# The 256 highest indexer scores of each row: from a bitwise search for the 256th score to eight at a time with max and match_replace

## The diff under test

The search for the 256th score is replaced by 32 pairs of instructions for each tile. `max` finds the eight highest values of each row of `index`, and `match_replace` overwrites these eight in `index` with -3e38; after 32 pairs the 256 highest are overwritten. The four pairs of a round stand where the four steps stood. `make_penalty` becomes one comparison with -1.5e38. The room that the ranks shared with the sample's queries and the wait of ScalarE that guarded it go too. In every place where the kernel calls it, the round `i` is a plain number, so the two `memset` lines under `if not isinstance(i, int)` are not emitted.

```diff
@@ -8,7 +8,6 @@
 F32R = mybir.dt.float32r
 F16 = mybir.dt.float16
 BF16 = mybir.dt.bfloat16
-I32 = mybir.dt.int32
 ALU = mybir.AluOpType
 ACT = mybir.ActivationFunctionType
 AX = mybir.AxisListType
@@ -38,6 +37,7 @@
 TOPK = 256
 SCALE = HD ** -0.5
 FAR = 1e30
+TAKEN = -3e38
 
 
 ROWS = {}
@@ -1907,9 +1907,8 @@
 
     q = room(256).rearrange("p (h q) -> p h q", h=2)
     q_s = room(128)
-    queries_room = room(1536)
-    qi = queries_room[:, 0:1024].rearrange("p (h q) -> p h q", h=8)
-    qi_s = queries_room[:, 1024:1536].rearrange("p (b q) -> p b q", b=4)
+    qi = room(1024).rearrange("p (h q) -> p h q", h=8)
+    qi_s = room(512).rearrange("p (b q) -> p b q", b=4)
     small = room(128)
     probs = room(LS)
     on = room(1024).rearrange("p (s c) -> p s c", s=2)
@@ -1934,11 +1933,9 @@
     probs_c = second[:, 4 * T + NPT * 128:4 * T + NPT * 128 + LS]
     assert 4 * T + NPT * 128 + LS <= 8 * T
     relu = probs[:, 0:2048].rearrange("p (s k) -> p s k", s=4)
-    low, inv, lam_rows = small[:, 0:2], small[:, 8:16], small[:, 24:25]
+    low, inv, best, lam_rows = small[:, 0:2], small[:, 8:16], small[:, 16:24], small[:, 24:25]
     total = small[:, 32:48].rearrange("p (s c) -> p s c", s=2)
     top = small[:, 48:50]
-    counted, sign, wanted, bound = (small[:, n:n + 1] for n in range(52, 56))
-    bound_bits, too_high = bound.bitcast(I32), small[:, 56:57].bitcast(I32)
     PT_BANK, TURN_BANK, OUT_BANK = 5, 4, 7
     mix = room(128)
     idle = m.om[:, 5:6]
@@ -1957,7 +1954,7 @@
 
     prompt_family, sample_family = Family("o", (0, 1)), Family("os", (0,))
     turned, moved = nc.alloc_semaphore("probs_turned"), nc.alloc_semaphore("probs_moved")
-    tested = nc.alloc_semaphore("bound_tested")
+    topk = nc.alloc_semaphore("topk_steps")
     rows_loaded = [nc.alloc_semaphore(f"cache_rows_loaded{n}") for n in range(2)]
     v_loaded = [nc.alloc_semaphore(f"cache_values_loaded{n}") for n in range(2)]
     fresh = nc.alloc_semaphore("cache_fresh")
@@ -2007,7 +2004,7 @@
     class Queries:
         pass
 
-    counts = {"turned": 0, "index": 0, "out": 0, "tested": 0}
+    counts = {"turned": 0, "index": 0, "out": 0}
 
     def count_on(name, n):
         counts[name] += n
@@ -2050,10 +2047,6 @@
         t.base = count_on("index", len(t.pieces))
         t.number = qt - 2
         return t
-
-    def ranks_of(t):
-
-        return (queries_room if t.sample else spare)[:, 0:LS // 2].bitcast(F16)[:, 0:t.nk]
 
     def flat(ap):
         return ap.rearrange("p a t -> p (a t)")
@@ -2361,51 +2354,26 @@
             nc.vector.memset(index[0:64, t.nk - 64:t.nk], -FAR).then_inc(corner, 1)
             dve.wait_ge(corner, t.number + 1)
 
-    EACH = 4
-
-    def tested_by(dve, op):
-
-        counts["tested"] += 1
-        op.then_inc(tested, 1)
-        dve.wait_ge(tested, counts["tested"])
-
-    def count_above(dve, t, than, op):
-
-        tested_by(dve, nc.vector.tensor_scalar(ranks_of(t), index[:, 0:t.nk], than, 0.0, op, ALU.add,
-                                               accum_out=counted))
-
-    def select(dve, t, steps):
-
-        for n in steps:
-            if n == 0:
-                count_above(dve, t, 0.0, ALU.is_ge)
-                tested_by(dve, nc.vector.tensor_scalar(sign, counted, TOPK - 0.5, None, ALU.is_ge))
-                nc.vector.tensor_scalar(wanted, sign, 2.0 * TOPK - 1 - t.nk, t.nk - TOPK + 1.0, ALU.mult, ALU.add)
-                nc.vector.memset(bound, 2.0)
-                tested_by(dve, nc.vector.tensor_scalar(sign, sign, 2.0, -1.0, ALU.mult, ALU.add))
-                tested_by(dve, nc.vector.tensor_scalar(index[:, 0:t.nk], index[:, 0:t.nk], sign, None, ALU.mult))
-                continue
-            bit = 1 << (31 - n)
-            count_above(dve, t, bound, ALU.is_ge)
-            tested_by(dve, nc.vector.tensor_scalar(too_high, counted, wanted, float(bit), ALU.is_lt, ALU.mult))
-            tested_by(dve, nc.vector.scalar_tensor_tensor(out=bound_bits, in0=too_high, scalar=bit >> 1, in1=bound_bits,
-                                                          op0=ALU.bitwise_xor, op1=ALU.bitwise_xor))
+    EACH = TOPK // 8 // 8
+
+    def select(dve, t, done, i, steps):
+
+        for k in steps:
+            at = i * (2 * EACH) + (done + 2 * k)
+            nc.vector.max(best, index[:, 0:t.nk]).then_inc(topk, 1)
+            dve.wait_ge(topk, at + 1)
+            if not isinstance(i, int):
+
+                nc.vector.memset(small[:, 122:123], 0.0)
+            nc.vector.match_replace(index[:, 0:t.nk], best, index[:, 0:t.nk], TAKEN).then_inc(topk, 1)
+            dve.wait_ge(topk, at + 2)
+            if not isinstance(i, int):
+                nc.vector.memset(small[:, 123:124], 0.0)
 
     def make_penalty(dve, t):
 
-        x, rank = index[:, 0:t.nk], ranks_of(t)
-        nc.vector.tensor_scalar(x, x, sign, None, ALU.mult)
-        tested_by(dve, nc.vector.tensor_tensor(bound, bound, sign, ALU.mult))
-        count_above(dve, t, bound, ALU.is_gt)
-        nc.vector.tensor_scalar(counted, counted, -1.0, float(TOPK), ALU.mult, ALU.add)
-        tested_by(dve, nc.vector.tensor_scalar(rank, x, bound, None, ALU.is_equal))
-        tested_by(dve, nc.vector.tensor_tensor_scan(rank, rank, rank, 0.0, ALU.add, ALU.max))
-        tested_by(dve, nc.vector.tensor_scalar(rank, rank, counted, None, ALU.is_gt))
-        tested_by(dve, nc.vector.scalar_tensor_tensor(out=rank, in0=x, scalar=bound, in1=rank, op0=ALU.is_le,
-                                                      op1=ALU.mult))
-        tested_by(dve, nc.vector.scalar_tensor_tensor(out=rank, in0=x, scalar=bound, in1=rank, op0=ALU.is_lt,
-                                                      op1=ALU.max))
-        nc.vector.tensor_scalar(penalty[:, 0:t.nk], rank, -FAR, None, ALU.mult).then_inc(selected, 1)
+        nc.vector.tensor_scalar(penalty[:, 0:t.nk], index[:, 0:t.nk], TAKEN / 2, -FAR, ALU.is_gt, ALU.mult)\
+            .then_inc(selected, 1)
         dve.wait_ge(selected, t.number + 1)
 
 
@@ -2427,6 +2395,12 @@
     sample_d = queries(NQ, "D")
     runs.append(("cache", [sample_d]))
     sample_index = runs[-3][0]
+    for n, t in enumerate(x for _, run in runs for x in run):
+        t.done = 0
+    for t, run in runs:
+        for x in run:
+            if x.topk:
+                x.done = (x.topk.number * 8 + (4 if x.kind == "C" else 0)) * 2 * EACH
 
     def each_round(engine, run, body):
 
@@ -2469,7 +2443,6 @@
                     turn_cache_scalar(act, None, 0, cache_d[2], "D")
                 elif before:
                     if before.sample:
-                        act.wait_ge(selected, before.number)
                         turn_cache_scalar(act, None, 0, cache_index[2], "I")
                     index_scalar(act, before)
                 if run[0].load:
@@ -2516,18 +2489,17 @@
                 def body(t, i, after):
 
 
-                    first = EACH * (i + (4 if t.kind == "C" else 0))
-                    steps = range(first, first + (EACH if t.topk else 0))
+                    steps = range(EACH if t.topk else 0)
                     early = steps[:-1] if len(t.f.units) > 1 else steps[:2]
                     for h in t.f.units[1:]:
                         maximum(dve, t, i, h)
                     if t.sample and after:
                         maximum(dve, *after, 0)
-                    select(dve, t.topk, early)
+                    select(dve, t.topk, t.done, i, early)
                     if after and not t.sample:
                         maximum(dve, *after, 0)
                     normalise(dve, t, i)
-                    select(dve, t.topk, steps[len(early):])
+                    select(dve, t.topk, t.done, i, steps[len(early):])
 
                 for t in each_round(dve, run, body):
                     pass
```

## What the kernel has to compute

```python
def dsa_attention(q, k, v, q_idx, k_idx, w_idx, q_pos):
    n_sel = min(TOPK_MAX, L // 4)          # 256
    ...
        score = jnp.einsum('bqhd,bsd->bqhs', qib, k_idx).astype(jnp.float32) * IDX_DIM ** -0.5
        index = jnp.einsum('bqhs,bqh->bqs', jax.nn.relu(score), wb.astype(jnp.float32)) * IDX_HEADS ** -0.5
        allowed = (k_pos[None, :] // CHUNK) <= (pb[:, None] // CHUNK)
        index = jnp.where(allowed[None], index, -jnp.inf)
        top_val, top_idx = lax.top_k(index, n_sel)
        ks = gather(k, top_idx)
        vs = gather(v, top_idx)
        ...
        p = jax.nn.softmax(s, axis=-1)
        o = jnp.einsum('bqkgs,bqskd->bqkgd', p.astype(v.dtype), vs)
```

## Baseline

| what | value |
|---|---|
| median of three executions | 4019.67 us (4016.99 to 4022.91) |
| the profiled execution, its own time | 4016.99 us |
| span in the profile | 4015.2 us |
| PE (matmul) busy | 3484.3 us (87%) |
| DVE busy | 1923.4 us (48%) |
| ACT busy | 890.8 us (22%) |
| DVE group of line 2374 (the counts), all widths | 265.4 us, x231 |

### One profiled run, no edit

One profiled execution on the slowest core, in us unless ns is written; L12 is line 12 of the kernel. 1 busy time (PEld: TensorE's weight loads), 2 busy tenths in 40 slices (PEclk: granted clock), 3 DMA queues, 4 the chain that ended last, 5 costly groups with the idle time before them and its releaser, 6 DMA issues. The chain is left out here.

```text
span 4015.2 us, 61405 instructions
## 1 busy us (share of the span) xinstructions
PE 3484.3 (87%) x26603; PEld 3173.9 (79%) x26603; DVE 1923.4 (48%) x3293; ACT 890.8 (22%) x1664; POOL 109.8 (3%) x51
## 2 busy tenths in 40 slices
PE   7988579968999999989996777787866899999996
PEld 6987369858999999989994445554546799999996
DVE  4416776535423232353213788887746532323245
ACT  1006311120301010102004444444431210101011
POOL 0010000002000000020000000000001100000001
PEclk9999589979999999999995688998887899999998
DMA  3101000021111111113210000002211011111111
GB/s 102 47 21 45 6 4 4 5 73 37 37 43 48 43 43 46 45 37 99 82 27 18 1 1 1 1 1 53 63 45 42 27 48 43 43 48 43 43 48 45
DMA packets 245730, 151.05 MB, mean 38 GB/s; under 512 B 33701, under 2 KB 239930, under 8 KB 244698
## 3 DMA queue, kind: packets, MB, share of 16 engines
q1 hardware_dynamic: 244504, 146.92, 12.3%
q10 hardware_dynamic: 962, 0.20, 0.0%
HBM read 127.08 MB, written 19.79 MB: 37 GB/s over the span
## 5 line engine op out<-in xcount | busy, mean ns | idle before, releaser
L239 PE MATMUL psum<-rounded,rounded 128*128 128x364 f32 x13464 | 2271.9, 330 | 66.0 <-DVE rounded L320 31.0
L239 PEld LDWEIGHTS psum<-rounded,rounded 128*128 128x128 f32 x13464 | 2256.1, 189 | 76.0 <-issue 64.4
L786 ACT ACTIVATE arena<-psum 128x1092 f32<-128x1092 f32 x64 | 69.4, 1084 | 1194.0 <-PE psum L239 1194.0
L800 DVE CAST rounded<-arena 128x1092 fp32r<-128x1092 f32 x64 | 46.7, 730 | 529.2 <-ACT arena L789 529.2
L225 DVE TENSOR_TENSOR rounded<-arena,rounded 128x1024 fp32r<-128x1024 f32 x187 | 276.7, 1479 | 6.5
L1554 PE MATMUL psum<-arena 64*64 64x64 f32 x8160 | 256.9, 220 | 23.9 <-POOL arena L1738 12.5
L1554 PEld LDWEIGHTS psum<-arena 64*64 64x64 f32 x8160 | 246.3, 136 | 35.4 <-DVE arena L1691 18.4
L2374 DVE TENSOR_SCALAR_CACHE_REDUCE arena<-arena 128x384 f16<-128x384 f32 (+6 forms) x231 | 265.4, 1149 | 4.3
L2139 PE MATMUL psum<-arena 128*128 128x128 f32 (+2 forms) x1424 | 217.3, 301 | 52.1 <-ACT arena L2206 50.1
L2139 PEld LDWEIGHTS psum<-arena 128*128 128x128 f32 (+1 forms) x1424 | 193.5, 210 | 77.0 <-issue 42.7
L223 DVE CAST rounded<-arena 128x1024 fp32r<-128x1024 f32 x187 | 128.6, 688 | 243.5 <-PE psum L239 229.2
(11 more groups left out here) (245 smaller groups left out, 2619.6 us busy)
## 6 DMA issues: line engine op xcount, KB each, us to landing
arena<-in_w_ff_up SPq DMA_DIRECT2D x128, 256.0 KB, 3.2
arena<-in_w_ff_down SPq DMA_DIRECT2D x128, 256.0 KB, 3.0
arena<-in_w_in_odd SPq DMA_DIRECT2D x44, 256.0 KB, 3.2
arena<-in_w_in_even SPq DMA_DIRECT2D x40, 256.0 KB, 3.4
x_kept<-arena SPq DMA_DIRECT2D x2, 4368.0 KB, 12.5
arena<-x_kept SPq DMA_DIRECT2D x2, 4368.0 KB, 13.4
arena<-in_x_prompt SPq DMA_DIRECT2D x1, 4096.0 KB, 18.0
arena<-in_cache_c_v SPq DMA_DIRECT2D x4, 1024.0 KB, 8.1
```

Source lines behind the costliest of these rows:

```text
L239: last = nc.tensor.matmul(m.ps[:, out:out + TB], rounded(m, w)[:, k, :], rounded(m, x(k))[:, b * TB:(b + 1) * TB], start=(k == 0 and n == ...
```

## Forecast, written ahead of the run

VectorE was taken to set the pace on long rows, with a little extra hidden on short ones. The terms 136 - 45 - 5 - 14 gave about 70 us more: 4090 us, range 4048 to 4122.

## On the chip

Run time went up by 2.5%.

| | before | after |
|---|---|---|
| median of four executions | 4020.12 us | 4121.08 us (4119.44 to 4125.68) |
| span in the profile | 4015.2 us | 4113.7 us |
| DVE busy | 1923.4 us | 2033.5 us |
| PE busy | 3484.3 us | 3526.5 us |

The ratio is 1.0248 (95% interval 1.0236 to 1.026): slower by 101 us.

What follows compares the result with a forecast made beforehand.

Steps and rivals of the forecast that it cites:

- Where VectorE sets the pace: Search rounds: VectorE bounds long rows, busy 75.17 of 85 us at 1024 keys, but only 43.54 of 60 at 512.
- The price of a pair: Each new search step, max plus match_replace: two dependent passes at 2.08 ns a key plus 0.35 us for both.
- The search as a whole: All seven tiles' searches: 136 us added, less 5 for old first steps and some 14 hidden in VectorE's idle time.
- the longer pairs: Search, 32 steps over seven tiles: two passes instead of one step add about 136 us.
- the longer first step of the old search: Start of each tile's search: the old, longer first step goes away, 5 us less.
- what hides in VectorE's idle time: Searches of 384 to 640 keys: some 14 us of the additions should hide while VectorE idles.
- The shorter penalty: make_penalty after each search: 16.3 us for the sample becomes about 1.3; 45 us less over seven tiles, nearly all exposed.

## Review

### Why the prediction was right on the direction, and 31 us low

The forecast was 4090 us, slower by 70, with a range that ended at 4122; measured were 4121 us, at the very end of the range.

The main cause of the loss is VectorE's time in the search. A bitwise step read the row once (2.90 us for 2112 keys with its small instructions); its replacement, max and match_replace, reads the row twice and takes 4.84 us, and there are 32 of either. With the search alone replaced and the old penalty's passes kept, the kernel was 133 us slower. With match_replace cut to half of each row, as many instructions and waits but 105 us fewer of passes, it ran 83 to 87 us faster than the kernel after the change. So it is mainly the length of the passes, not the chain of dependent instructions.

*Where VectorE sets the pace* was read rightly: it was forecast to do so on long rows, and with 1024 keys it was busy 75 of 85 us before and 81 of 85 after. One detail was misread: the gaps of before were called mostly VectorE's own waits between dependent instructions, but 5.6 of the 9.8 us were waits for TensorE. TensorE's granted clock fell in the stretch from the index of 1024 keys to that of the sample, from 0.93 to 0.84 (a mean over stretches at 2.4 and at 1.2 GHz). That looks like a cause and isn't one: unused matmuls that lifted it to 0.92 left the stretch at 139 us.

*The price of a pair* was forecast at 2.08 ns a key plus 0.35 us, from the row maximum. The slope was right, the constant is 0.45 us, which makes 22 us over 224 pairs. match_replace is two instructions, and the first, a load of the eight values, takes 92 ns, 20.6 us over 224 pairs. The Trainium skill, "VectorE: DVE Perf Modes", section "Two Vector instructions with no wait between them", lists MATCH_VALUE_LOAD and MATCH_REPLACE_8 as two instructions; the trace agrees, with 224 of each.

*The search as a whole* was forecast at 136 - 5 - 14 = 117 us more: the longer pairs, less the longer first step of the old search, less what hides in VectorE's idle time. (The forecast's own price makes the first term 132, not 136.) It came to 121 us in the trace, but by luck, as two misses cancel: VectorE's work grew by about 151 us instead of 131, and about 30 us hid instead of 14. The waits of the row maxima for scores alone fell by 26 us, from 72.1 to 46.2.

*The shorter penalty* is the step that failed. The penalty becomes one pass, and the forecast took 45 us off as "nearly all exposed, as the next index and scores wait for it". The instructions did lose 52.5 us (57.0 to 4.4), but the stretches from a penalty to the next search, or to the penalty's end for the sample, lost only 28.5 us, and 25.6 of those at two places: the penalty of 1024 keys, whose end ScalarE waited for before it could turn the sample's keys, and the sample's own, whose end the scores wait for. The other five run beside PE's matmuls for the next index, which begin as the penalty begins and last about 16 us for 1024 keys; without the long penalty VectorE waits for those pieces instead, 41.7 us where it waited 19.5. With the penalty shortened alone the kernel gained 16 us, not 45, and these stretches lost 21 us in its trace. Of the 7 us more with the whole change, 5 lie at the sample's index, where TensorE's granted clock was higher (0.94 against 0.86) and its wait for the cached keys shorter (1.6 against 4.4 us), so they are not the short penalty's alone.

The sum by the measured terms is 121 - 28.5 = 92 us inside the stage. The 6 us left of the 98.5 between the two profiled spans lie outside it and weren't traced to the change.

### What to carry to other kernels

Count the passes over the data, not the results per instruction: 32 rounds of eight maxima with replacement are 64 passes and 32 small loads, a bitwise search is 32 passes, and on rows of hundreds of keys the pass dominates (1.10 of the 1.24 us of a pair with 384 keys). When an instruction before a hand-over is shortened, look at what runs beside it: the gain ends where the next engine's work, already under way, becomes the wait. A lower clock on an engine that is waiting is not yet a cause; what the pacing engine was doing tells.

### What the runs showed of the hardware

Max and match_replace on f32 rows go at the pace of a reduction, about 1.04 ns a key (2356 and 2343 ns for 2112 keys, 1223 and 1208 for 1024), about 1.8 times the multiply by a scalar on the same row (1320 ns). On a short tile the time went with TensorE's granted clock: in the kernel with only the penalty shortened, the search of 512 keys ran at a mean clock of 0.91 and took 60.1 us; before the change it ran at 0.74 and the same search took 67.3 us. VectorE was busy 52.8 us in both, TensorE 41.6 us in the one and 50.6 in the other. That is one execution of each, and no run changed the clock there alone: the unused matmuls raised it to 0.93 after the change, but took time of TensorE themselves, and that search took 74.1 us instead of 71.7.
